# Holding the up matrices of the third and fourth duo outside the ring instead of the gate and up matrices of the fifth and sixth

## The chip, the cores and the metric

The kernel runs on one core of a Trainium2 chip. The time is that of one execution on the device, in microseconds (us). TensorE is called PE in the profile's rows, VectorE DVE, ScalarE ACT, GpSimd POOL, SyncE SP; PEld is TensorE's loading of weights.

## The reference

A bidirectional encoder trunk of two layers over 256 tokens of width 1024. Each layer adds a mixer (windowed attention and spatial gating in layer 0, dilated attention in layer 1), cross-attention to 256 memory tokens, and a mixture of 16 experts in four groups. The change touches the experts alone:

```python
def hier_moe(h, w_grp, b_grp, w_exp, b_exp, w_gate, w_up, w_down):
    ...   # top expert group of a token, the top two experts in it, their weights: gate
    y = jnp.zeros((t.shape[0], d), jnp.float32)
    for gi in range(MOE_GROUPS):
        hid = jax.nn.silu(jnp.einsum('td,edf->tef', t, w_gate[gi])) * jnp.einsum('td,edf->tef', t, w_up[gi])
        hid = hid * gate[:, gi, :, None]
        y = y + jnp.einsum('tef,efd->td', hid, w_down[gi])
    return y.reshape(bsz, s, d).astype(h.dtype)
```

Every expert has three matrices of 1024 x 512 or 512 x 1024 in float32, 2 MiB each; both layers together read 96 of them, 201 MB of the 282 MB that the kernel moves.

## The kernel before

The two layers run one after the other on one core, each as mixer, cross-attention and experts. TensorE works through all of it in one written order.

**The experts.** The 16 experts are worked off in eight duos, 0 to 7. Each expert has 64 slots for tokens; a duo's two experts stand side by side in the two halves of TensorE's columns. A duo has three products: gate and up (1024 deep, into banks 0 and 1), and down (512 deep, from the hidden rows that VectorE makes of silu(gate) times up). Each product reads a pair of matrices, and is 32 matmul rows of the trace, (128*64, 512 columns). The order, PRODUCTS (lines 428 to 431), is gate 0, up 0, then for each duo q gate q+1, down q, up q+1, and at the end gate 7, up 7, down 6, down 7. Between these stand the gathering of the next group's tokens and, from the third duo on, for every second duo, the scatter of a finished group's rows (line 1957).

**The ring and the held matrices.** Weights come through a ring of six slots of 2 MiB (RING, SLOT). The 48 matrices of a layer have the numbers m = 0 to 47 in the order of PRODUCTS, two for each product (PLACE). Five of them don't go through the ring: they stand in areas that other stages of the layer have left by then, and are loaded before the experts begin (lines 685 to 716). HELD (line 438) says which number has which area: spare, late, third and fourth, which the change concerns, and early, for the first up matrix of duo 0. The other 43 have the ring numbers 0 to 42 of the layer, given in order by ring_index (line 468).

**The queue.** SyncE's queue issues the ring loads in the order of their numbers. load (line 619) waits, for the load with number n, until the semaphore ring_used says that load n - 6 has been used up: TensorE raises it at the end of a product's first matrix (line 1993), and for its second matrix at the next matmul that goes through giving_back (lines 1439 and 1998). A product on held matrices raises nothing. Nine of the early loads are taken apart into quarters (QUARTERED), issued as quarters of the slot come free; the last pairs are taken apart too (lines 724 to 734). TensorE waits for the landing of both its matrices ahead of each product (matrix_in, lines 475 and 1976).

After the experts of layer 0 the queue goes on with the weights of layer 1's mixer, through the same ring.

Of the kernel before, what the change touches and what calls it, by code (L numbers as in the profile page):

```python
# [52 lines left out]
DUOS = EXPERTS // 2  # L53
# [57 lines left out]
def encoder(nc, x, mem, norm_gains, ln_final, rel_table, even_w_in, even_w_out,  # L111
# [3 lines left out]
    with ExitStack() as ctx:  # L115
# [313 lines left out]
        for q in range(DUOS - 2):  # L429
            PRODUCTS += [("gate", q + 1), ("down", q), ("up", q + 1)]  # L430
        PRODUCTS += [("gate", DUOS - 1), ("up", DUOS - 1), ("down", DUOS - 2), ("down", DUOS - 1)]
        PLACE = {p: 2 * n for n, p in enumerate(PRODUCTS)}
        SPARE = PLACE["gate", DUOS // 2]
        LATE = SPARE + 1
        THIRD = PLACE["gate", DUOS // 2 + 1]
        FOURTH = PLACE["up", DUOS // 2 + 1]
        EARLY = PLACE["up", 0]
        HELD = {SPARE: (spare_slot, spare_in), LATE: (late_slot, late_in), THIRD: (third_slot, third_in),
                FOURTH: (fourth_slot, fourth_in), EARLY: (early_slot, early_in)}
        W_ODD = W_MOE0 + MATRICES - len(HELD)  # L440
# [130 lines left out]
        def out_made(eng, name):  # L571
            eng.wait_ge(s_ps, 2 * len(PRODUCT) * WHOLE + 1 + OUT_ORDER.index(name))
# [45 lines left out]
        def _(sp):  # L618
# [38 lines left out]
            def experts(l):  # L657
                weights = {"gate": expert_w_gate, "up": expert_w_up, "down": expert_w_down}

                def rows_of(m):  # L660
                    kind, q = PRODUCTS[m // 2]
                    src, e = weights[kind], 2 * q + m % 2
                    return src[l, e % GROUPS, e // GROUPS].rearrange("(p c) n -> p (c n)", p=P)
# [19 lines left out]
                else:  # L683
                    sp.wait_ge(s_ps, 2 * len(PRODUCT) * WHOLE)
                sp.dma_start(spare_slot, rows_of(SPARE)).then_inc(spare_in, 16)
                sp.dma_start(third_slot, rows_of(THIRD)).then_inc(third_in, 16)
                if l == 0:
                    sp.dma_start(fourth_slot, rows_of(FOURTH)).then_inc(fourth_in, 16)
                half = slice(0, SLOT // 2), slice(SLOT // 2, SLOT)
# [4 lines left out]
                def late(n):  # L694
                    sp.dma_start(late_slot[:, half[n]], rows_of(LATE)[:, half[n]]).then_inc(late_in, 16)

                for m in range(MATRICES - 6):
                    if m == RING // 2:
                        if l:
                            out_made(sp, "22")  # L700
                            sp.dma_start(fourth_slot, rows_of(FOURTH)).then_inc(fourth_in, 16)
                            late(1)
# [2388 lines left out]
```

## Time and profile before

| | us |
|---|---|
| median of 3 runs | 959.36 |
| lowest and highest | 959.04, 959.75 |
| the profiled execution | 960.15 |
| its span, first to last instruction | 958.2 |
| mean granted clock of TensorE | 0.997 of full |

The page has the busy time of each engine, then the span in 40 slices of 24 us: the busy share in tenths, the share of the 16 DMA engines and the rate in GB/s. The experts of layer 0 run from 214 to 409 us, those of layer 1 from 751 to 946. A row of the timeline is a run of like instructions: start, length, engine, line, what is written and read, how many, and in brackets how long the engine stood idle ahead of it and what ended that. The starts of a DMA in SP's rows (SPq) are the issues; its landing is another time, which the chain of waits gives where something waited on it.

### The profile page before, as it was taken

The page shows a single profiled execution, that of the slowest core. Times are in us where ns is not written, and L with a number is a line of the kernel's source. Part 1 is how long each engine was busy: PE and PEld are TensorE (multiplying, and loading weights), DVE is VectorE, ACT ScalarE, POOL GpSimd, SP SyncE. Part 2 cuts the span into 40 slices and gives each one's busy share as a digit, 9 for nine tenths or more (in the row PEclk, how much of TensorE's full clock was granted, in tenths as well). Part 3 has the DMA queues.
Part 4 walks back from the last instruction along what each step waited for, and adds up shares of the span by engine and source line. Part 5 has one row for each costly group of instructions (what it writes and reads, how often), then busy time and mean ns, then how long its engine had stood idle before and what let it go on. Part 6 is the DMA issues. An engine that isn't in the chain of part 4 may idle for free.

```text
span 958.2 us, 12420 instructions
## 1 busy us (share of the span) xinstructions
PE 936.7 (98%) x4970; PEld 584.1 (61%) x4970; DVE 381.3 (40%) x792; ACT 200.0 (21%) x405; POOL 20.4 (2%) x42
## 2 busy tenths in 40 slices
PE   9999999999999999999999999999999999999996
PEld 5578558653333333377999999999576533333332
DVE  3325422332121212166675676665544512112124
ACT  3005402323112221121011011100124321212102
POOL 0110000000000000000000000000000000000000
PEclk9999999999999999999999999999999999999998
DMA  9994285359999999999876567553875899999994
GB/s 338 314 363 139 88 358 212 132 200 397 409 428 429 426 425 422 402 277 258 210 196 154 148 144 183 164 186 114 350 285 221 314 410 423 427 426 425 420 418 158
DMA packets 119751, 282.53 MB, mean 295 GB/s; under 512 B 5127, under 2 KB 83287, under 8 KB 108697
## 3 DMA queue, kind: packets, MB, share of 16 engines
q1 hardware_dynamic: 118256, 278.18, 78.6%
q0 software_dynamic: 1168, 3.40, 1.0%
q8 instruction: 32, 0.52, 0.2%
q10 hardware_dynamic: 280, 0.31, 0.1%
q14 instruction: 15, 0.11, 0.0%
HBM read 280.76 MB, written 1.11 MB: 294 GB/s over the span
## 4 chain that ended last, share of the span: by engine, by line
PE 88%; DMA 9%; DVE 1%; issue 0%; SPq 0%; ACT 0%; POOL 0%; POOLq 0%; DVEq 0%; ACTq 0%
PE banks L1446 82%; DMA ring<-expert_w_up_in 7%; PE banks L1449 4%; PE banks L1957 2%; DMA ring<-expert_w_down_in 2%; DVE scratch L2876 0%; SPq L734 0%; DVE nrm L2497 0%; ACT late L880 0%; DVE h L2360 0%; POOL var L1385 0%; DVE late L873 0%; POOLq L115 0%; DVE late L967 0%; DVE mx L2562 0%
## 5 line engine op out<-in xcount | busy, mean ns | idle before, releaser
L1446 PE MATMUL banks<-ring,scratch 128*64 128x512 f32 (+2 forms) x1696 | 422.6, 568 | 7.4 <-DMA ring<-expert_w_up_in 5.9
L1446 PEld LDWEIGHTS banks<-ring,scratch 128*64 128x64 f32 (+1 forms) x1696 | 159.3, 147 | 211.9 <-issue 210.5
L1446 PE MATMUL banks<-late,ring 128*128 128x256 f32 (+1 forms) x704 | 119.8, 330 | 0.8 <-ACT late L880 0.7
L1072 ACT ACTIVATE scratch<-banks 128x512 f32<-128x512 f32 (+4 forms) x84 | 57.9, 702 | 274.3 <-PE banks L1449 185.3
L1446 PEld LDWEIGHTS banks<-late,ring 128*128 128x128 f32 x704 | 107.4, 191 | 11.0 <-issue 1.6
L1446 PE MATMUL banks<-scratch 128*128 128x128 f32 (+5 forms) x492 | 110.5, 390 | 1.4 <-DVE scratch L2876 1.4
L2870 DVE TENSOR_SCALAR scratch<-banks 32x1024 f32<-32x1024 f32 x28 | 34.2, 1223 | 190.8 <-PE banks L1446 190.6
L1446 PEld LDWEIGHTS banks<-scratch 128*128 128x128 f32 (+2 forms) x492 | 60.8, 173 | 44.6 <-issue 38.5
L1446 PE MATMUL banks<-ring,late 128*128 128x512 f32 (+3 forms) x288 | 83.9, 442 | 0.0
L1446 PE MATMUL banks<-scratch,ring 128*128 128x128 f32 (+1 forms) x464 | 68.6, 304 | 0.0
L1446 PEld LDWEIGHTS banks<-scratch,ring 128*128 128x128 f32 x464 | 62.7, 191 | 5.3 <-issue 1.3
L1446 PEld LDWEIGHTS banks<-ring,late 128*128 128x128 f32 x288 | 48.8, 190 | 25.4 <-issue 21.0
L1446 PE MATMUL banks<-late,scratch 128*128 128x128 f32 (+2 forms) x384 | 58.2, 306 | 0.0
L2846 DVE TENSOR_TENSOR scratch<-banks,scratch 128x512 f32<-128x512 f32 x16 | 16.9, 1054 | 98.5 <-PE banks L1446 98.5
L1446 PEld LDWEIGHTS banks<-late,scratch 128*128 128x128 f32 (+1 forms) x384 | 45.8, 187 | 0.4
L1072 ACT ACTIVATE late<-banks 128x384 f32<-128x384 f32 (+2 forms) x15 | 6.4, 424 | 144.7 <-PE banks L1446 144.7
L2994 DVE TENSOR_TENSOR late<-banks,late 128x384 f32<-128x384 f32 (+1 forms) x42 | 19.1, 454 | 33.2 <-PE banks L1446 33.2
L1446 PE MATMUL banks<-scratch,late 128*128 128x192 f32 (+2 forms) x144 | 31.7, 362 | 0.0
L2972 DVE TENSOR_TENSOR scratch<-ring,scratch 128x1536 f32<-128x1536 f32 (+1 forms) x21 | 31.1, 1483 | 0.1
L2360 DVE TENSOR_TENSOR h<-banks,h 128x512 f32<-128x512 f32 x20 | 13.8, 692 | 35.5 <-PE banks L1446 35.5
L1214 ACT ACTIVATE scratch<-banks 128x512 f32<-128x512 f32 x16 | 17.2, 1073 | 51.0 <-PE banks L1446 51.0
L1446 PEld LDWEIGHTS banks<-scratch,late 128*128 128x128 f32 x144 | 24.3, 190 | 4.3 <-issue 3.6
(213 smaller groups left out, 673.7 us busy)
## 6 DMA issues: line engine op xcount, KB each, us to landing
ring<-expert_w_gate_in SPq DMA_DIRECT2D x22, 2048.0 KB, 14.7
ring<-expert_w_down_in SPq DMA_DIRECT2D x18, 2048.0 KB, 14.1
ring<-odd_w_in_in SPq DMA_DIRECT2D x72, 512.0 KB, 6.6
ring<-expert_w_up_in SPq DMA_DIRECT2D x16, 2048.0 KB, 16.8
ring<-expert_w_down_in SPq DMA_DIRECT2D x40, 512.0 KB, 10.6
ring<-expert_w_up_in SPq DMA_DIRECT2D x32, 512.0 KB, 10.8
scratch<-expert_w_gate_in SPq DMA_DIRECT2D x4, 2048.0 KB, 10.0
ring<-expert_w_gate_in SPq DMA_DIRECT2D x16, 512.0 KB, 8.4
```

The source lines that it names most:

```text
L1072: return nc.scalar.activation(dst, src, ACT.Copy)
L1214: nc.scalar.activation(silu_of_duo(q).rearrange("p c f -> p f c"), bank[0].rearrange("p (f c) -> p f c", c=FC), ACT.Silu).then_inc(silu_sb, 1)
L1446: return giving_back(nc.tensor.matmul(dst, lhsT, rhs, start=start, stop=stop))
L1449: return giving_back(nc.tensor.transpose(dst, src, order))
L1957: nc.tensor.matmul(b[:, :], scat[:, t, :], ysb[:, t, f * 512:(f + 1) * 512], start=True, stop=True).then_inc(ready, 1)
L2360: v.tensor_tensor(r, b[:, :], r, ALU.add).then_inc(resid, 1)
L2846: v.tensor_tensor(hid.rearrange("p c f -> p f c"), bank[1].rearrange("p (f c) -> p f c", c=FC), silu_of_duo(q).rearrange("p c f -> p f c") ...
L2870: last = v.tensor_scalar(dst, src, 1.0, None, ALU.mult)
L2972: v.tensor_tensor(out, plus, minus, ALU.subtract).then_inc(w_sums, 1)
L2994: last = v.tensor_tensor(to[:, 0:cols], b, plus, ALU.add)
```

## The change

PLACE numbers the matrices; duos count from 0, so ("up", 2) is the up product of the third duo. Before, the numbers held were 22 and 23 (gate of the fifth duo), 28 and 32 (the first matrices of gate and up of the sixth); after, they are 14 and 15 (up of the third duo), 20 and 21 (up of the fourth). Nothing else is edited; the ring numbers, the waits and the rows that are loaded follow from HELD.

```diff
@@ -430,10 +430,10 @@
             PRODUCTS += [("gate", q + 1), ("down", q), ("up", q + 1)]
         PRODUCTS += [("gate", DUOS - 1), ("up", DUOS - 1), ("down", DUOS - 2), ("down", DUOS - 1)]
         PLACE = {p: 2 * n for n, p in enumerate(PRODUCTS)}
-        SPARE = PLACE["gate", DUOS // 2]
+        SPARE = PLACE["up", 2]
         LATE = SPARE + 1
-        THIRD = PLACE["gate", DUOS // 2 + 1]
-        FOURTH = PLACE["up", DUOS // 2 + 1]
+        THIRD = PLACE["up", 3]
+        FOURTH = THIRD + 1
         EARLY = PLACE["up", 0]
         HELD = {SPARE: (spare_slot, spare_in), LATE: (late_slot, late_in), THIRD: (third_slot, third_in),
                 FOURTH: (fourth_slot, fourth_in), EARLY: (early_slot, early_in)}
```

## Rows read from the trace of the kernel before

**Rows 1.** The page: DMA share and rate in 40 slices of the span.
```profile
DMA  9994285359999999999876567553875899999994
GB/s 338 314 363 139 88 358 212 132 200 397 409 428 429 426 425 422 402 277 258 210 196 154 148 144 183 164 186 114 350 285 221 314 410 423 427 426 425 420 418 158
```

**Rows 2.** By stretch: length, busy time of each engine, clock, DMA share, GB/s.
```profile
205.00:410.00 205.00, 200.72 (x927) 74.51 (x926) 45.32 (x89) 44.86 (x78) 0.00 (x0) 1.00 0.99 402
410.00:700.00 290.00, 289.96 (x2068) 267.70 (x2067) 187.35 (x295) 36.12 (x80) 1.31 (x3) 1.00 0.69 194
745.00:950.00 205.00, 200.38 (x934) 75.10 (x934) 51.63 (x121) 48.12 (x83) 0.48 (x1) 1.00 0.95 393
```

**Rows 3.** Waits: who waited for whom, total us, times, longest.
```profile
PE banks L1446 <- DMA ring<-expert_w_up_in: 5.9, 4, 2.0
```

**Rows 4.** Timeline of TensorE, layer 0, from down 1 to up 4.
```profile
255.81 10.52 PE L1446 MATMUL banks<-ring,scratch 128*64 128x512 f32 x48
268.37 7.09 PE L1446 MATMUL banks<-ring,scratch 128*64 128x512 f32 x32 [2.03 <-DMA ring<-expert_w_up_in]
...
297.83 7.09 PE L1446 MATMUL banks<-ring,scratch 128*64 128x512 f32 x32 [1.41 <-DMA ring<-expert_w_up_in]
...
312.35 13.90 PE L1446 MATMUL banks<-ring,scratch 128*64 128x512 f32 x64
```

**Rows 5.** Timeline of TensorE, layer 1, from up 2 to up 4.
```profile
804.77 7.09 PE L1446 MATMUL banks<-ring,scratch 128*64 128x512 f32 x32 [1.12 <-DMA ring<-expert_w_up_in]
...
821.13 3.65 PE L1446 MATMUL banks<-ring,scratch 128*64 128x512 f32 x16
...
834.15 7.09 PE L1446 MATMUL banks<-ring,scratch 128*64 128x512 f32 x32 [1.33 <-DMA ring<-expert_w_up_in]
...
848.68 13.90 PE L1446 MATMUL banks<-ring,scratch 128*64 128x512 f32 x64
```

**Rows 6.** Chain of waits: issue, time to landing, what landed.
```profile
252.30 15.93 DMA ring<-expert_w_up_in
...
279.42 18.28 DMA ring<-expert_w_up_in
...
815.82 18.20 DMA ring<-expert_w_up_in
...
927.36 16.32 DMA ring<-expert_w_down_in
```

**Rows 7.** The last ring load of layer 0: its issue, and issue to landing.
```profile
L734 SPq DMA_DIRECT2D ring<-expert_w_down_in x1: 432/432/432, 390.9 to 390.9; - x1
...
DMA to landing us min/median/max: 15.7/15.7/15.7
```

**Rows 8.** Timeline of TensorE, last expert matmuls of layers 0 and 1.
```profile
398.05 10.62 PE L1446 MATMUL banks<-ring,scratch 128*64 128x512 f32 x48
...
943.82 1.94 PE L1446 MATMUL banks<-ring,scratch 128*64 128x512 f32 x8 [0.64 <-DMA ring<-expert_w_down_in]
```

**Rows 9.** Timeline of SP's queue, layer 0: issues of ring loads.
```profile
275.45 4.30 SPq L622 DMA_DIRECT2D ring<-expert_w_up_in  x2
288.40 0.85 SPq L622 DMA_DIRECT2D ring<-expert_w_down_in  x2
296.44 2.79 SPq L622 DMA_DIRECT2D ring<-expert_w_up_in  x2
```

**Rows 10.** Single 2 MiB loads on an idle queue: issues, and issue to landing.
```profile
L622 SPq DMA_DIRECT2D ring<-expert_w_gate_in x2: 327/328/328, 174.2 to 193.3; - x2
L622 SPq DMA_DIRECT2D ring<-expert_w_up_in x1: 328/328/328, 160.3 to 160.3; - x1
...
DMA to landing us min/median/max: 7.7/7.8/7.8
...
L622 SPq DMA_DIRECT2D ring<-expert_w_down_in x1: 328/328/328, 743.1 to 743.1; - x1
...
DMA to landing us min/median/max: 8.6/8.6/8.6
```

## The prediction

> Times below are microseconds from the start of the span. A product is named by its letter and duo: g3 is the gate product of the fourth duo (duos count from 0), u2 the up product of the third, d4 a down product. Each takes a pair of matrices of 2 MiB.
>
> **What bounds the kernel now.** I read the page's slices first: in the two expert stages the DMA row stands at 9, at 425 to 429 GB/s in their middle, and below that between them [rows 1]. The table by stretch gives the same per stage: TensorE 200.72 of 205 us and a DMA share of 0.99 in the first expert stage, 200.38 and 0.95 in the second, and between them a stage where TensorE has no idle time and DMA runs at 0.69 [rows 2]. So the expert stages have two limits that lie close together, and the change touches only these. The list of waits then tells how much of TensorE's time is lost to the loads of this stage: 5.9 us in four waits on up matrices in the ring [rows 3]. The timeline of TensorE places two of them in layer 0, 2.03 ahead of u2 (268.37) and 1.41 ahead of u3 (297.83), [rows 4], and two in layer 1, 1.12 and 1.33 [rows 5]. These are the products whose matrices the change puts outside the ring.
>
> The decisive question is whether DMA ever pauses in these stages. The chain of waits has the transfers on which TensorE waits, from issue to landing [rows 6]. The second matrix of u2, ring load 14 counted from the stage's first, lands at 252.30 + 15.93 = 268.23; the second of u3, load 20, at 279.42 + 18.28 = 297.70. That is six loads in 29.47 us, 4.91 each. The full rate of the page, 428 GB/s, gives 2.097 MB / 428 = 4.90, the same. The last one, load 42, lands at 390.9 + 15.7 = 406.6 in layer 0 [rows 7] and at 927.36 + 16.32 = 943.68 in layer 1 [rows 6]: 22 loads after load 20 in 108.9 and 109.7 us, 4.95 and 4.98 each. So from u2 to the last matrix the engines stream with next to no gap. And TensorE needs that last load at once: its matmuls end 2.1 us behind the landing in both layers (408.67 and 945.76), in layer 1 after a wait of 0.64 [rows 8]. The end of each expert stage is the end of the DMA stream. TensorE's four waits are where it runs into that stream; without them it would reach the last matrix sooner and wait there.
>
> **The change part by part.** It moves no transfer ahead of the stage: the borrowed areas are filled by the same instructions at the same times, only with u2 and u3 instead of g4, half of g5 and half of u5. Their number stays, so the ring still carries 43 loads, as many bytes. The quartered loads keep their places in the ring. What costs nothing: u2 and u3 need no ring load, and their areas were filled long before; their other input, the hidden rows, is ready when d1 ends, since TensorE's wait shows a DMA as the last releaser [rows 4]. Matmuls read the borrowed areas at the same pace. The stage between the experts is carried along: both its first loads and TensorE come later by the same amount, and no wait shows there [rows 2].
>
> What it gives at first: u2 starts when d1 ends, 255.81 + 10.52 = 266.33. In this view a product right behind another starts 0.2 before its end, so u2 comes 2.2 earlier, and u3 1.6 more: 3.8 by g4 in layer 0. In layer 1, 1.3 and then 2.8 [rows 5].
>
> What it takes is in the order in which ring slots come free. A load may be issued when the load six places before it has been used; the queue's rows show it, a pair of issues behind each ring product: 275.45 and 279.42 behind u2 (a later matmul gives the second slot back), 288.40 and 288.9 behind g3, 296.44 and 298.9 behind d2 [rows 9]. Today u2 and u3 free slots, and the queue is always far enough ahead. After the change u2 and u3 free none. Ring loads 17 to 24 become g4, d3, u4, g5, and the issues of loads 19 and 20 move from u2's end to g3's, those of 21 and 22 to d2's, those of 23 and 24 from d2's end to g4's. So the question is whether an issue then comes too late to keep the stream going. A transfer that finds the engines idle lands 7.7 to 7.8 us after its issue (three rows in layer 0 [rows 10]), of which 4.9 are the stream; I take 7.75, since it is the same size, ring and queue. So a load lands at the later of two times: 4.9 behind the load before it, or 7.75 behind its own issue.
>
> Layer 0. Load 18 lands as now at 297.70 - 2 x 4.9 = 287.9. g3 ends now at 288.4, where the load behind it is issued [rows 9], after the change at 286.2; load 19 is issued then and lands at 286.2 + 7.75 = 293.95 instead of 292.8: a gap of 1.15. Loads 20, 21 and 22 follow at 4.9, to 308.65; their issues, at g3's end, d2's end (296.4 - 2.2 = 294.2) and u3's start, are early enough. Then TensorE does u3 and g4, and u3 frees nothing: load 23 waits for g4, which ends now at 312.5 (d3 starts at 312.35, [rows 4]) and then at 308.7. It lands at 308.7 + 7.75 = 316.45, against 297.70 + 3 x 4.9 = 312.4 today. The stream is late by **4.05**, and this one load sets it, since the first gap is contained in it. From load 25 on, issues (d3's end, 315.6) lead again by more than 7.75, and every later load comes at 4.9 behind the last, 4.05 late.
>
> Layer 1. The same with its own rows [rows 5, 6]: load 18 at 824.2, g3's end 821.13 + 3.65 - 1.3 = 823.5, load 19 at 831.25 (now 829.1). g4's end 848.85 (d3 starts at 848.68) - 2.8 = 846.05, load 23 at 853.8 against 834.02 + 14.7 = 848.7: **5.1** late. TensorE has gained less here, so the gap is larger.
>
> What is late next: TensorE, 3.8 (2.8) ahead at g4, meets the late stream between g6 and u6, falls back to it, and reaches the last matrix with it. The end of layer 0 moves from 406.6 + 2.07 to 410.65 + 2.07, that of layer 1 by 5.1. Sum: **+9.15**. The profiled execution took 960.15 (span 958.2), 0.8 above the median of 959.36, and would become 969.3; the median becomes **968.5**.
>
> The one unseen cost is a load that is issued as the stream runs dry, since none is so now. Its upper bound is the row of 8.6 us for an idle start at 743.12, behind which a second transfer was issued at once [rows 10]: 0.85 more per layer, 970.2. Its lower bound is a load that follows without any of the 2.85 that precede the stream, because the engines are still draining the one before: 308.7 + 4.9 is 313.6, 1.2 late in layer 0, and 2.25 in layer 1: +3.45, 962.8. I take 7.75, to which the rows are nearest: the stream has been dry for some 2 us by the time g4 frees its slot.
>
> The Trainium skill ("DMA: Bandwidth & Descriptors", Anatomy of one DMA) gives a fixed cost near 2.0 us plus bytes at 436 GB/s. For 2 MiB that would be an estimate of 6.8, where this trace has 7.7 to 7.8; the sum by it would be 7.25 and the time 966.6. The page's figures are for transfers that GpSimd issues, these come from SP, and the measurement decides.
>
> **The rivals.** (a) The stream doesn't break: the queue holds enough work through u2, g3, u3 and g4, so that load 23 lands at 312.4 and the end stays that of the stream. For it: loads now land 14 to 18 us behind their issue, a long queue [rows 6]. Against it: between d2's and g4's release lie 14 us in which nothing may be issued, and load 22 ends at 308.65. Time: 959.4, no change. (b) TensorE is the limit, and its four waits are simply gone: 959.36 - 5.9 = 953.5, faster. For it: TensorE is busy for 200 of 205 us, and in layer 0 no wait is shown at the last matrix. It decides if the last loads land before TensorE is there by more than 3.4. Against it: they land 2.1 ahead of the end of matmuls that take 1.94 by themselves [rows 8]. The Trainium skill ("Perfetto Trace Analysis", Optimization Strategies) says to optimize what leaves the matmul engine waiting, and would point this way; the trace agrees that these were its longest waits in the stage, not that they set the end. (c) The starved loads cost more, because SP's issues come later or the landing takes longer: up to 972.
>
> **How the numbers follow.** Forecast (a stream broken twice per layer) 0.84, with 963 to 971 for its bounds; (a) 0.08; (b) 0.05; (c) 0.03. The range of 963 to 972 leaves out (a), (b). A measurement of this kernel tells 0.2%, 1.9 us, from no change. Slower 0.87, same 0.08, faster 0.05.
>
> **What would show it.** The waits of TensorE at u2 and u3 are gone in both layers; issues of a pair stand behind g3, d2 and g4 with 14 us between the last two; the load issued behind g4 lands some 7.75 later; the moving rate dips in that slice; new waits of TensorE on the ring appear between g6 and the last down product, and the last landing of each layer is 4 to 5 us later. I am wrong if load 23 lands well within 7 us of its issue, or if TensorE's end isn't tied to the last landing.

## The result, and the profile after

| us | before | after |
|---|---|---|
| median | 959.56 (4 runs, 959.04 to 960.48) | 970.73 (4 runs, 969.4 to 972.7) |
| the profiled execution | 960.15 | 969.4 |
| its span | 958.2 | 967.6 |

Slower: the ratio is 1.0115, with a 95% interval of 1.0102 to 1.0129. The profiled execution is 9.25 us longer than before's, where the sum said 9.15; the median is 2.2 above the forecast of 968.5.

The two lines of the page of the kernel after that answer to [rows 1], DMA share in tenths and GB/s in slices of 24 us:

```profile
DMA  9993294369999999999876558552884999899994
GB/s 338 319 356 129 87 383 182 131 239 397 413 389 378 429 429 423 403 283 252 207 203 152 141 140 199 170 184 88 348 327 188 348 409 426 366 379 427 427 417 175
```

In each expert stage two slices are new: 389 and 378 where [rows 1] have 428 and 429, 366 and 379 where they have 427 and 426. The table of after by stretch (length, busy time of PE, PEld, DVE, ACT, POOL, granted clock, DMA share, GB/s) puts the dip of layer 0 closer:

```profile
300.00:308.00 8.00, 8.00 (x40) 2.77 (x38) 1.45 (x3) 0.60 (x1) 0.00 (x0) 1.00 0.91 387
308.00:316.00 8.00, 8.00 (x40) 2.62 (x38) 0.65 (x1) 1.72 (x2) 0.00 (x0) 1.00 0.84 319
316.00:335.00 19.00, 18.96 (x84) 6.86 (x80) 5.59 (x7) 3.93 (x8) 0.00 (x0) 1.00 1.01 430
```

The rate falls to 319 GB/s while TensorE works without a pause; then it is back. SP's queue shows why (start, length and line of the issues, as in [rows 9]; layer 0, then layer 1):

```profile
285.93 0.80 SPq L622 DMA_DIRECT2D ring<-expert_w_down_in  x2
293.97 1.19 SPq L622 DMA_DIRECT2D ring<-expert_w_up_in  x2
308.44 1.19 SPq L622 DMA_DIRECT2D ring<-expert_w_gate_in  x2
...
850.43 1.19 SPq L622 DMA_DIRECT2D ring<-expert_w_gate_in  x2
```

Loads 19 and 20 go out from 285.93 on (g3's end), 21 and 22 from 293.97 on (d2's end; load 22 itself at 294.82), and then nothing until 308.44 (g4's end): 13.6 us, in which u3 and g4 run and u3 frees no slot. Ahead of load 19 it is 18.9 us, from load 18's issue at 266.99, with u2 and g3. The two loads that head a pair behind such a stretch, 19 and 23, from issue to landing:

```profile
L622 SPq DMA_DIRECT2D ring<-expert_w_down_in x1: 328/328/328, 285.9 to 285.9; - x1
...
DMA to landing us min/median/max: 7.8/7.8/7.8
...
L622 SPq DMA_DIRECT2D ring<-expert_w_gate_in x1: 328/328/328, 308.4 to 308.4; - x1
...
DMA to landing us min/median/max: 7.7/7.7/7.7
```

The stream as it lands, worked out from the landing notices of the ring loads in layer 0 (time of landing; step from the load before; lead, the time from issue to landing). A break is a step that is long because the load was issued too late:

```
load        before                 after
        lands  step  lead     lands  step  lead
 18     287.9  5.00  18.5     287.6  4.86  20.6
 19     292.8  4.90  17.4     293.7  6.14   7.8
 20     297.7  4.88  18.3     298.6  4.89  12.3
 21     302.6  4.89  14.2     303.5  4.91   9.5
 22     307.5  4.91  18.7     308.5  5.00  13.7
 23     312.4  4.89  15.9     316.2  7.66   7.7
 24     317.6  5.21  18.7     321.3  5.15  12.0
 27     332.3  4.90  12.9     335.9  4.89  13.8
 28     337.2  4.89  16.9     341.6  5.68  15.5
 29     342.1  4.89  15.8     346.5  4.90  11.4
 42     406.6  1.32  15.8     411.0  1.33  16.0
```

TensorE's timeline of after shows the other side: u2 and u3 run without a wait, and the waits come back behind them. Layer 0, the pieces of g6, d5 and u6, and the last expert matmuls (start, length, what, how many, in brackets the idle time before):

```profile
351.55 3.65 PE L1446 MATMUL banks<-ring,scratch 128*64 128x512 f32 x16 [1.57 <-DMA ring<-expert_w_gate_in]
...
361.29 7.09 PE L1446 MATMUL banks<-ring,scratch 128*64 128x512 f32 x32 [1.91 <-issue]
371.14 8.52 PE L1446 MATMUL banks<-ring,scratch 128*64 128x512 f32 x32 [2.76 <-DMA ring<-expert_w_up_in]
...
402.28 10.84 PE L1446 MATMUL banks<-ring,scratch 128*64 128x512 f32 x48
```

That is 6.24 us of waiting in layer 0 where [rows 4] show 3.44 in this layer. In layer 1 the same three are 1.50, 1.93 and 2.95. In the list of waits (total us, times, longest) the three sorts stand in three lines, the one at d5 without the name of a DMA (load 32, its second matrix, lands at 361.20, just ahead of the start at 361.29), and the first line, which answers to [rows 3], looks almost unchanged:

```profile
PE banks L1446 <- DMA ring<-expert_w_up_in: 5.7, 2, 2.9
...
PE banks L1446 <- issue: 4.2, 3, 1.9
...
PE banks L1446 <- DMA ring<-expert_w_gate_in: 3.1, 2, 1.6
```

A reader who compares that line alone sees 5.9 become 5.7 and finds no loss. What the waits cost is in the stage: from the first expert matmul to the end of the last, layer 0 takes 199.60 us instead of 194.92 (+4.68), layer 1 199.67 instead of 194.69 (+4.98). Between the two stages lie 342.39 us after and 342.40 before. With a start that is 0.23 earlier that makes 4.68 + 4.98 - 0.23 = 9.43 of the span's 9.4.

### The profile page after: what moved, and what is told of

It is laid out like the page before. It is cut to its first block, busy times and chain, and to the rows that moved or that the text cites. A ratio compares the mean times of both kernels' runs of the same rounds, so it can differ in the third digit from the quotient of the medians.

```text
span 967.6 us, 12420 instructions
## 1 busy us (share of the span) xinstructions
PE 939.3 (97%) x4970; PEld 584.1 (60%) x4970; DVE 381.4 (39%) x792; ACT 199.9 (21%) x405; POOL 20.4 (2%) x42
## 4 chain that ended last, share of the span: by engine, by line
PE 89%; DMA 8%; DVE 1%; issue 0%; ACT 0%; POOL 0%; SPq 0%; POOLq 0%; DVEq 0%; ACTq 0%
PE banks L1446 82%; PE banks L1449 5%; DMA ring<-expert_w_up_in 4%; DMA ring<-expert_w_gate_in 3%; PE banks L1957 2%; DMA ring<-xkv_w_in 1%; DVE scratch L2876 0%; DVE nrm L2497 0%; ACT late L880 0%; DVE h L2360 0%; POOL var L1385 0%; DVE late L873 0%; POOLq L115 0%; DVE late L967 0%; DVE mx L2562 0%
## 5 line engine op out<-in xcount | busy, mean ns | idle before, releaser
L1446 PE MATMUL banks<-ring,scratch 128*64 128x512 f32 (+2 forms) x1696 | 412.8, 572 | 13.5 <-DMA ring<-expert_w_up_in 5.7
L1446 PEld LDWEIGHTS banks<-ring,scratch 128*64 128x64 f32 (+1 forms) x1696 | 156.0, 148 | 227.3 <-issue 226.2
L1446 PE MATMUL banks<-scratch 128*128 128x128 f32 (+5 forms) x492 | 95.5, 390 | 1.5 <-DVE scratch L2876 1.5
L1446 PEld LDWEIGHTS banks<-scratch 128*128 128x128 f32 (+2 forms) x492 | 57.2, 173 | 38.3 <-issue 32.2
```

The costliest lines, as they stand in the source:

```text
L1446: return giving_back(nc.tensor.matmul(dst, lhsT, rhs, start=start, stop=stop))
```

## The experiments

In the expectations S is the prediction's account (the ring's stream breaks because no slot comes free through u2, g3, u3 and g4, and the stage ends when the stream does); other letters stand for the rivals told beside them. Medians of the kernel before, beside which each was run, were 960.0 for e0 to e3, 960.13 for e4 to e7, 959.38 for e8 to e10 and 960.37 for e11; so the ratios are compared, not the times.

**The changed kernel once more (e0).** No edit.

> The changed kernel once more, beside the halves of the change. Theory S (the end of each expert stage is the end of the DMA stream, which breaks where ring loads 19 and 23 are issued too late): 969 to 973, the last landing of each layer some 4.5 and 9.3 us later than before. Theory W (what counts is where TensorE waits and how its clock answers): the same, but the profiles of slower executions would show more stretches at half clock.

Measured: 971.55 (969.52 to 972.15), ratio 1.0118 (1.0097 to 1.0138). The eight runs of the changed kernel fall into two groups: three at 969.4 to 969.5 with a mean granted clock of 0.995 to 0.996, and five at 971.2 to 972.7 with 0.990 to 0.994. This run's profile is of the second group, and one stretch tells what it has more. The start of layer 1's experts, in this profile and then in that of after:

```profile
751.00:758.20 7.20, 6.51 (x33) 6.40 (x33) 4.27 (x30) 2.15 (x3) 0.00 (x0) 0.53 0.83 348
```

```profile
751.00:758.20 7.20, 6.51 (x47) 4.55 (x47) 6.18 (x46) 4.18 (x8) 0.00 (x0) 1.00 0.80 337
```

The granted clock is 0.53 here (the 1.2 GHz level from 751.29 to 758.12) and 1.00 there; with it g0 comes 3.0 us later, beside a difference of the two executions of 972.15 - 969.4 = 2.75. So by these two profiles the median's excess over the forecast goes with the clock, not with the stream.

**Up 2 alone (e1), up 3 alone (e2).** Held: both matrices of u2, with the first of g5 and of u5 as before; then both of u3, with g4's as before.

```diff
-        SPARE = PLACE["gate", DUOS // 2]
+        SPARE = PLACE["up", 2]
```

> Half of the change: u2 (both matrices) outside the ring; the first matrices of g5 and u5 stay outside as before. Theory S: only the first break remains, load 19 issued at g3's end: 1.1 us late in layer 0 and 2.1 in layer 1, so 3.2 over the kernel before, 962.7; load 23 is issued behind u3 again and lands 4.9 behind load 22. Rival P (each held up product costs the same): half of the 11 us, 965. Theory W: TensorE loses the wait at u2 and finds another of 2 to 3 us at u4, 960 to 961.

```diff
-        THIRD = PLACE["gate", DUOS // 2 + 1]
-        FOURTH = PLACE["up", DUOS // 2 + 1]
+        THIRD = PLACE["up", 3]
+        FOURTH = THIRD + 1
```

> The other half: u3 (both matrices) outside the ring in place of the first matrices of g5 and u5; both of g4 stay outside. u3 and g4 then follow each other without a release, from d2's end to d3's, 21 us. Theory S: load 25 is issued at d3's end, 317.8 in layer 0 after a release at 297.3, and lands 7.75 later, 3.35 late in each layer: 6 to 6.7 over before, 965 to 966, though half of the change. Rival P: half, 965. Theory W: the waits at u2 stay, 965 needs new waits of 3 us in each layer.

Measured: 965.5, ratio 1.0065 (1.0046 to 1.0083), and 968.23, ratio 1.0088 (1.0071 to 1.0105): 5.5 and 8.2 us, together 13.7 where the whole change costs 11.2. Each was dearer than S expected, by some 2.8 and 2 to 3. By the time alone e1 fits rival P (965) and not S (962.7), and e2 is 2 to 3 above both; what speaks for S here is the place and the size of the breaks, and what speaks against P is the next group of runs. In the first, load 19 is issued at 285.69 and lands 7.6 later, as said (7.7 in layer 1); but load 23, whose lead is 14, takes a step of 6.09 (6.19 in layer 1), where S had 4.9. TensorE meets it at u4:

```profile
319.45 8.78 PE L1446 MATMUL banks<-ring,scratch 128*64 128x512 f32 x32 [3.80 <-DMA ring<-expert_w_up_in]
```

The 8.78 are 7.09 of work at full clock and 1.7 lost at half clock right behind the wait. In the second, the queue has its hole between these two rows:

```profile
295.93 1.19 SPq L622 DMA_DIRECT2D ring<-expert_w_gate_in  x2
317.26 1.19 SPq L622 DMA_DIRECT2D ring<-expert_w_down_in  x2
```

Load 25, issued at 317.26, lands 8.0 later with a step of 8.22 (8.52 in layer 1), a gap of 3.3 to 3.6 as S had it; then load 28 takes 5.62 and 6.18. What follows: each half breaks the stream by itself, once per layer, at the place and by the gap that S gives; but behind each break comes one more overlong step (0.7 to 1.3) that S doesn't have, and the two halves don't add: with both, the lateness of one break is contained in that of the other. They aren't halves in every respect: e2 holds g4 whole right behind u3, which the change doesn't.

**One matrix of each pair (e3, again as e10; e9).** The same four areas, but with the first matrix of u2 and of u3, and of g5 and u5 as before.

```diff
-        SPARE = PLACE["gate", DUOS // 2]
-        LATE = SPARE + 1
+        SPARE = PLACE["up", 2]
+        LATE = PLACE["up", 3]
```

> Four products with one matrix outside the ring each: u2, u3, g5, u5. Each frees one slot, so no issue comes too late. Theory S: the stream never breaks and ends where it ends before: 958.2 to 959.5, although TensorE's waits at u2 and u3 nearly go (a wait of about 1 us at u2 and one at u4 remain or appear). Theory that TensorE's waits are lost time: 3 to 4 us faster than before, 955.5. Rival P: slower than before, since u2 and u3 are held here too, 962 or more.

> One matrix outside the ring of each of u2, u3, g5 and u5, once more with more rounds: 957.5 to 959.5, a ratio to the kernel before of 0.998 to 0.9995.

And a wider spread: one matrix each of u2, u3, g4 and u5 (the edit above, and `THIRD = PLACE["gate", DUOS // 2]`).

> One matrix outside the ring of each of u2, u3, g4 and u5 (the run with u2, u3, g5 and u5 had a wait of 1.3 and 0.8 left at u4). Theory S: the stream doesn't break and ends as before; the wait at u4 goes, since the ring is one load further on by then: the same end, 957.5 to 959, with TensorE waiting only about 1 us at u2 ahead of the last matrix.

Measured: 958.17 in the first run, ratio 0.9986 (0.9976 to 0.9995), and 959.13 when it was run again, 0.9997 (0.9988 to 1.0006); the wider spread 958.81, 0.9994 (0.9985 to 1.0003). Each product now frees at least one slot: in e3 every step from load 15 to load 36 is 4.9 (one of 5.37 aside), no lead is below 10.4, and the cost of the change is gone though half of u2 and u3 is still held. The list of waits of the first of these runs answers to [rows 3]:

```profile
PE banks L1446 <- DMA ring<-expert_w_up_in: 3.3, 4, 1.3
```

TensorE's waits on up matrices fall from 5.9 to 3.3 us and the time hardly changes: the interval of the first run lies just under 1, that of its repetition spans it. What TensorE gains early it waits for at the last product, in layer 0 of e3 0.24 and then 0.79 us, where the kernel before shows no wait ([rows 8]); the stage takes 195.00 us instead of 194.92:

```profile
406.14 1.94 PE L1446 MATMUL banks<-ring,scratch 128*64 128x512 f32 x8 [0.79 <-DMA ring<-expert_w_down_in]
```

So TensorE's waits at u2 and u3 weren't what set the time (rival b), and holding a part of u2 and u3 costs nothing. Nor is a whole product outside the ring enough to break the stream: the kernel before holds both matrices of g4, and its queue pauses there as long as that of after does ahead of load 23. In this row loads 26 and 27 stand together, issued at 305.77 and 319.41:

```profile
305.77 13.97 SPq L622 DMA_DIRECT2D ring<-expert_w_down_in  x2
```

What differs is the lead with which the pause is met. The next load's lead is smaller by as much as the pause is longer than a step of 4.9. Before, load 26 has 21.6, and 21.6 + 4.9 - 13.6 leaves the 12.9 that load 27 shows in the table. After, the longer pause at u2 and g3 has used the lead up (20.6 + 4.9 - 18.9 = 6.6, less than the 7.8 that load 19 takes); load 22 has 13.7, and 13.7 + 4.9 - 13.6 = 5.0 is less than the 7.7 that load 23 takes. So the stream breaks where the pauses without a release have used up the lead.

**One load late, in the kernel before (e11).** HELD, TensorE's order and all releases stay as before; the first matrix of u4, ring load 23, and with it the loads behind it in the queue (24 to 26), waits until the hidden rows of duo 3 are transposed, which is about when the changed kernel issues its load 23.

```diff
+                    if m == PLACE["up", 4]:
+                        sp.wait_ge(hT_ps, l * DUOS + 4)
```

> The kernel before with its own held matrices, and one wait more in SP's queue: ring load 23 (first matrix of u4) is issued only when TensorE is half through g4, 309 in layer 0 and 845 in layer 1, instead of 296 and 833. TensorE's order, the held areas and all releases are those of before. Theory S: load 23 lands 7.75 behind its issue, 316.7 instead of 312.4 and 853.0 instead of 848.7, the stream is 4.3 late in each layer and a further 0.5 to 1 comes from the loads behind it (the first and last engine's parts of a load, 2.3 to 3 us apart, are 0.8 apart behind a break): 968.5 to 970.5, though TensorE still waits at u2 and u3 and finds one new wait at u4. Theory that it is the held up matrices: no change, 959 to 961.

Measured: 970.69 (970.2 to 971.19), ratio 1.0111 (1.0094 to 1.0127), beside 1.0115 for the whole change. The issue in SP's queue, and its landing:

```profile
308.31 0.80 SPq L622 DMA_DIRECT2D ring<-expert_w_up_in  x2
```

```profile
L622 SPq DMA_DIRECT2D ring<-expert_w_up_in x1: 328/328/328, 308.3 to 308.3; - x1
...
DMA to landing us min/median/max: 9.3/9.3/9.3
```

Load 23 lands at 317.6 with a step of 10.76 (10.49 in layer 1) instead of 4.89, the steps behind it up to load 34 are 4.9 in both layers, and the last landing is at 411.6 instead of 406.6. TensorE keeps its waits at u2 (2.02, 1.26) and u3 (1.39, 1.29) and has a new one at u4 (3.88, 3.60). The stages take 200.58 and 199.43 us, 5.65 and 4.74 more than before. One late issue per layer, with the held matrices as they were, costs about what the change costs: a break of the stream is carried to the end of the stage. That the two ratios are so near each other is in part chance: this break is larger (5.9 and 5.6), since the landing took 9.3 (9.0 in layer 1), 1.5 more than for the changed kernel's late loads, but no step up to load 34 is overlong behind it. About rival (a) this run says nothing, since its issue is late by construction. The time is just above the expected 968.5 to 970.5.

**Giving the stream slack.** Half of each of d4's two matrices isn't loaded, 2 MiB less per layer, in the changed kernel (e4) and in the kernel before (e5):

```diff
-                        load(ring_index(l, m), matrix(l, m), rows_of(m))
+                        cut = SLOT // 2 if m in (PLACE["down", 4], PLACE["down", 4] + 1) else SLOT
+                        load(ring_index(l, m), matrix(l, m)[:, 0:cut], rows_of(m)[:, 0:cut])
```

> The changed kernel with half of each of d4's two matrices left unloaded (the product runs on what stood in the slots), so that the stream of each layer is 4.9 us shorter behind the second break. Theory S: the waits at g6 and d5 go, that at u6 shrinks to 2 us, and each expert stage ends some 4.5 to 4.9 earlier: 9 to 10 less than the changed kernel, 960 to 962. Theory that the held areas or the new order cost TensorE's own time: no change, 970 to 972.

> The same loads left out of the kernel before (the product of d4 runs on what stood in the slots). There TensorE and the stream reach the end of the stage together, so a shorter stream alone gives only the wait at the last matrix of layer 1: 0 to 1 us less than before, 958.5 to 960. If the stream alone were the limit there, 9 to 10 less, 950.

Measured: 964.62, ratio 1.0056 (1.0039 to 1.0074), and 958.77, ratio 0.9987 (0.9978 to 0.9997). The changed kernel gets some 6 back (970.73 - 964.62) of the 9.8 that 4.9 per layer would be. The rest goes into a third break: with less to load the queue runs dry again, load 29 is issued at g5's end, lands 7.7 later and takes a step of 6.82 (7.17). Its end is still the stream's, in layer 0 after a wait at the last matrix:

```profile
408.27 1.94 PE L1447 MATMUL banks<-ring,scratch 128*64 128x512 f32 x8 [0.77 <-DMA ring<-expert_w_down_in]
```

The kernel before gains 1.4, its ratio just under 1. This is weaker than it looks, for its stream breaks too: loads 31 and 32 are now issued late (leads of 7.7), and their steps are 5.45 and 7.73. So the last landing of layer 0 comes only 0.9 us sooner (405.66 instead of 406.60, in an execution whose experts start 0.5 sooner), and what a stream shorter by 4.9 would bring isn't shown. TensorE does its last 48 matmuls without a wait and ends at 408.40 instead of 408.67: in that layer the two limits lie close together.

**Quarters against the break.** If a matrix may be issued as quarters of its slot come free, a slot is used again before its product ends. The changed kernel with loads 19, 20, 23 and 24 in quarters (e8):

```diff
-        QUARTERED = {0: (0, 1), 2: (0,), 3: (0, 1), 5: (0, 1), 7: (0, 1)}
+        QUARTERED = {0: (0, 1), 2: (0,), 3: (0, 1), 5: (0, 1), 7: (0, 1), 13: (0, 1), 17: (0, 1)}
...
-                                sp.wait_ge((gate_ps, up_ps, gate_ps, y_ps, up_ps)[turn], l * DUOS + (1, 1, 2, 1, 2)[turn])
+                                sp.wait_ge((gate_ps, up_ps, gate_ps, y_ps, up_ps, gate_ps, gate_ps)[turn],
+                                           l * DUOS + (1, 1, 2, 1, 2, 4, 5)[turn])
...
-                            if m in (0, 2, 4, 8) and i == 1 and c in (1, 3, 5):
+                            if m in (0, 2, 4, 8, 16, 22) and i == 1 and c in (1, 3, 5):
```

> The changed kernel, held matrices and order as they are, but the four loads behind g3 and g4 (ring loads 19, 20, 23, 24) are taken apart into quarters, each issued as TensorE is done with that quarter of g3 or g4. The first quarter behind g4 is then issued some 6 us earlier. Theory S: both breaks are gone; a quartered pair takes 10.2 instead of 9.8 us of the stream, so each layer ends 0.4 to 0.8 later than in the kernel before, 960.5 to 962.5, 9 to 10 less than the changed kernel, and the waits at g6, d5 and u6 are under 1 us. Theory that the held up matrices or a later stage cost the time: no change, 970 to 972.

Measured: 967.41, ratio 1.0082 (1.0067 to 1.0098): about 3 of the 11 us come back, where 9 to 10 were expected. SP's queue in layer 0:

```profile
302.49 6.75 SPq L677 DMA_DIRECT2D ring<-expert_w_gate_in  x8
```

The break at load 19 is gone (load 20 lands at 297.65). But the quarters of 23 and 24 can't be issued before g4 itself uses its slots, from 302.49 on, and load 24 lands at 319.4, 11.9 behind load 22 where two steps are 9.8. So the remedy doesn't reach the larger break. Of the rest, load 37 of layer 0 takes a step of 9.13 where before and after have 7.45, and there is a half-clock stretch at u6, as in after; what each of them costs wasn't told apart.

**The other way round.** Loads 11 to 14, which before issues in quarters, whole: in the version with one matrix of each pair (e6), and in the kernel before (e7). QUARTERED is cut, and with it the two places where TensorE counts those quarters.

```diff
-        QUARTERED = {0: (0, 1), 2: (0,), 3: (0, 1), 5: (0, 1), 7: (0, 1)}
+        QUARTERED = {0: (0, 1), 2: (0,), 3: (0, 1)}
```

> One matrix outside the ring of each of u2, u3, g5, u5, and the loads behind the first down and the second up product (ring loads 11 to 14) issued whole instead of in quarters. In the trace of before a quartered pair takes 10.2 us of the stream and a whole pair 9.8. Theory S: two pairs give 0.8 in layer 0; in layer 1 loads 11 and 13 are issued just too late to be whole without a gap, so 0 to 0.8: 956.5 to 958, and faster than the kernel before by 0.2 to 0.3%. Theory W (TensorE's waits count): the waits at u2 shrink by as much and the end too, the same number.

> The kernel before with ring loads 11 to 14 issued whole. Theory S: load 11 of layer 0 can be issued at 245 and lands at 252.7 with no gap, so u2 and u3 and the end come 0.8 earlier; layer 1 unchanged or 0.5 earlier: 958.5 to 959.5.

Measured: 960.73, ratio 1.0011 (1.0001 to 1.0021), and 961.61, ratio 1.0023 (1.0011 to 1.0034), 2 to 4 us slower than expected. The issue in e6, from its queue's timeline, and issue to landing of this pair:

```profile
244.58 1.19 SPq L622 DMA_DIRECT2D ring<-expert_w_down_in  x2
```

```profile
DMA to landing us min/median/max: 7.7/10.2/12.7
```

Load 11 is issued at 244.58 (its first quarter at 239.88 in the kernel before) and lands 7.7 later. In layer 1 that is a break (a step of 6.32), at another place and made by issuing late rather than by freeing late; in layer 0 it is hardly one (4.97). In both layers load 12, whose lead is 13, then takes an overlong step, 5.87 and 6.58, like those behind the breaks of the other runs. Quarters were expected to cost something; without them both kernels are a little slower (ratios of 1.0023 for e7, and of 1.0011 for e6 beside 0.9986 and 0.9997 for e3 and e10).

## Why the prediction came out right

**The end of the stage is the end of the stream.** Right, and shown: one late issue per layer in the kernel before costs 1.1% (e11), with steps of 4.9 behind it up to load 34; waits of TensorE that shrink without a change of the stream come back at the last product (e3) and bring nothing that two runs agree on (e3, e10). The Trainium skill ("Perfetto Trace Analysis", Optimization Strategies) says that, where the matmul engine is idle, the engines that block the critical path are to be optimized; here the change removed waits of the matmul engine, its longest in these stages, but left the stream that it waits for as long as before, and the kernel became slower.

**Where the issues go and how late they land.** Right: load 19 behind g3 lands at 293.7 (forecast 293.95), load 23 behind g4 at 316.16 (316.45); in layer 1 load 23 lands at 858.28, which less the 4.44 by which that stage starts later is 853.84 (853.8). The one price that no row of before showed, the landing of a load issued to a dry stream, was taken as 7.75 and measured as 7.6 to 7.9 in after (7.5 to 7.7 in e0). The reason given for it, that the stream has been dry for some 2 us when g4 frees its slot, doesn't come out of the prediction's own times, which have load 22 landing at 308.65 and g4's end at 308.7. In the trace load 22's last notice comes at 308.50, behind the issue of load 23 at 308.44; but the DMA share is 0.07 from 307.5 to 308.5 already, so the engines had been without work for about 1 us. Load 19 was issued 1.6 us ahead of load 18's last notice (287.56) and took 7.8 all the same. The estimate of 6.8 from the Trainium skill ("DMA: Bandwidth & Descriptors", Anatomy of one DMA) is below every one of these landings, and the measurements decide. The lower bound, a load that follows without the 2.85 ahead of its stream, didn't occur.

**The sum.** 9.15 against 9.25 in the profiled execution, nearer than its terms are. Each layer was carried as the lateness of load 23 alone. Measured, load 28 adds 0.8 in each layer (a step of 5.68 and 5.67 instead of 4.9): "every later load comes at 4.9 behind the last" is the step that failed. In layer 0 that makes 4.68 where 4.05 stood. In layer 1 it is offset, because the kernel before has such a step of its own (load 38, 3.86 instead of 2.48) which the kernel after doesn't have at that place: 4.98 where 5.1 stood. Behind load 28, the steps of layer 0 to the last are those of before within 0.1. Together the stages are 9.66 longer, 0.5 more than the sum. That the execution comes within 0.1 of it is luck: the first expert matmul came 0.23 earlier in this execution, and 0.18 less is added outside the span.

**TensorE falls back to the stream between g6 and u6.** Right: 1.57, 1.91 and 2.76 there. Not foreseen: its clock falls there. The stretch behind the last of these waits, in after:

```profile
371.00:374.00 3.00, 2.86 (x8) 1.12 (x10) 0.00 (x0) 0.00 (x0) 0.00 (x0) 0.50 0.98 415
```

At the lower level (1.2 GHz) from 370.65 for 3.41 us, u6 takes 8.52 instead of 7.09. Yet TensorE still meets the stream at the end: its last expert matmul ends 2.08 us behind the last landing in layer 0, as in before (2.07), and 2.23 instead of 2.08 in layer 1. So it cost nearly nothing in this execution. Without that fall, TensorE in e0 is earlier behind u6 and waits 0.53, 0.51 and 0.76 at the last down products of layer 0, and ends 2.07 behind the last landing all the same. In e0's profile the fall lies elsewhere, at the start of layer 1's experts, and there it goes into the time.

**The median.** 970.73 against 968.5, inside the range of 963 to 972, but with three of the eight runs above its upper end. The forecast took the distance of its one profiled execution from the median (0.8) as that of the changed kernel. The runs of the changed kernel spread over 3 us with the granted clock, and the typical one is 1.3 above its profiled execution. This is the term that the 2.2 come from: 0.8 + 1.3, and 0.1 of the sum.

**The rivals.** (a), no break: refuted by the leads of 7.7 and 7.9 and the steps of 7.66 and 8.04 at load 23. (b), TensorE as the limit: refuted by the result and by e3; e5 adds only that it lies close behind. (c), a dearer break: not in the landing itself (7.6 to 7.9), but in the step behind it and in the clock; that it came as 972 in some executions is for another reason than the one given.

## What to carry to other kernels

Where a ring of buffers is fed in order and its stream is what ends the stage, the place of a buffer outside the ring decides not only whose wait is spared but which uses free slots: count, for each load, the time between the release that lets it be issued and its turn in the stream, and keep it above what a single load takes from issue to landing (here 7.7 us, of which 4.9 are the stream). The same four areas cost 1.1% when they hold two whole products near each other, and the stream stays whole when they hold one matrix of each of four products, or, as in the kernel before, one whole product at a place where the queue is 21.6 us ahead. Here a wait of the busiest engine that was spared early came back before the end of the stage; look first at the last landing and at what the engine does behind it.

## What the runs showed of the hardware

**A load to a dry queue.** A 2 MiB load that finds the stream drained lands 7.5 to 8.0 us after its issue in five kernels (after, e1, e2, e4, e5), as the three single loads of layer 0 in [rows 10] do (7.7 to 7.8; the fourth, with another load right behind it, takes 8.6). With the hole made by a wait (e11) it was 9.0 to 9.3. In both layers a 16 KB instruction load of 0.9 to 1.0 us starts inside that landing (at 313.9 and 855.6), where after has one while the engines are without work, ahead of load 23 (at 307.9 and 849.4); that this is the reason wasn't tested.

**The spread of the sixteen engines.** Each ring load gives sixteen landing notices, as many as there are DMA engines. From the first to the last of them, worked out from the trace of after, layer 0:

```
load                       18    19    20    22    23    24    27    28
lands (last notice)     287.6 293.7 298.6 308.5 316.2 321.3 335.9 341.6
first to last notice     2.31  0.81  0.81  0.94  0.83  1.10  1.06  1.84
```

In the kernel before and in e3 the spread is 1.8 to 3.2 us from load 8 on (0.8 to 0.9 at the single loads of [rows 10] in layer 0); at a load behind a break it is 0.6 to 1.1 (also in e1, e2 and e4, not in e11, where it stayed at 2.0 to 2.4 and the load landed some 1.5 later), and later it grows back, for the most part in one jump, at the load with the overlong step. In after (load 28), in e1 (load 23: 1.17 to 2.38 in layer 0) and in e2 (load 28) a 16 KB instruction load of about 1 us lies inside that step, and so it does at load 38 of layer 1 in the kernel before (1.84 to 3.18). That a break lines the engines up, and that the next instruction load then sets one of them back once more, is argued from these coincidences; no run took the instruction load away.

**The clock.** Stretches of 3.41 us at the lower level stand behind the new waits (2.7 to 3.9 us) of several versions: at u6 in after, e4 and e8, at u4 in e1 and e11, in both layers. In e2 waits of 2.75 and 2.84 at u6 are followed by one only in layer 1. In e0's profile the program of after has the same waits without that fall, and a longer one of 6.83 us at 751.29 instead. So the same work cost 2.75 us more in one execution than in the other, and a single profile of a kernel that waits doesn't show which.
